# Down projections of a gated MLP as seven quadrant products instead of eight

**Trace summary.** One profiled execution on the slowest core, in us unless ns is written; L12 is line 12 of the kernel. 1 busy time (PEld: TensorE's weight loads), 2 busy tenths in 40 slices (PEclk: granted clock), 3 DMA queues, 4 the chain that ended last, 5 costly groups with the idle time before them and its releaser, 6 DMA issues.

```text
span 2022.7 us, 24656 instructions
## 1 busy us (share of the span) xinstructions
PE 2000.8 (99%) x9316; PEld 1651.8 (82%) x9316; DVE 1236.0 (61%) x1701; ACT 914.1 (45%) x1411; POOL 341.6 (17%) x238
## 2 busy tenths in 40 slices
PE   8999999999999999999999999999999999999999
PEld 8988667887888888888888888888788888888887
DVE  5288884599777777534535245449877777753433
ACT  6234666646545555423435522344554555532321
POOL 0022101252232222000102000225322222200000
PEclk9999999999999999999999999999999999999999
DMA  5111000412523322444444211142253233244344
GB/s 175 30 43 31 28 17 17 161 41 84 177 68 89 94 68 70 169 147 141 146 146 120 68 42 32 52 146 63 68 172 94 68 89 92 78 151 148 141 143 175
DMA packets 193647, 196.50 MB, mean 97 GB/s; under 512 B 32768, under 2 KB 147968, under 8 KB 193536
## 3 DMA queue, kind: packets, MB, share of 16 engines
q1 hardware_dynamic: 193392, 194.81, 30.7%
q10 hardware_dynamic: 144, 0.21, 0.0%
HBM read 159.33 MB, written 35.65 MB: 96 GB/s over the span
## 4 chain that ended last, share of the span: by engine, by line
PE 83%; issue 12%; DVE 4%; ACT 1%; POOL 0%; POOLq 0%; ACTq 0%; DVEq 0%
PE bank L798 21%; PE bank L799 21%; PE bank L800 21%; PE bank L553 4%; PE bank L554 4%; PE bank L555 4%; PE bank L655 1%; PE bank L656 1%; PE bank L657 1%; PE bank L739 1%; PE bank L719 1%; DVE bl L1467 1%; PE bank L706 1%; PE bank L936 1%; PE bank L708 0%
## 5 line engine op out<-in xcount | busy, mean ns | idle before, releaser
L798 PE MATMUL bank<-bh,spl 128*128 128x512 f32 x1064 | 414.9, 390 | 4.6 <-DVE spl L1467 4.4
L800 PE MATMUL bank<-bh,spl 128*128 128x512 f32 x1064 | 414.0, 389 | 0.0
L799 PE MATMUL bank<-bl,spl 128*128 128x512 f32 x1064 | 413.9, 389 | 0.0
L798 PE MATMUL bank<-hid_h,down_h 128*128 128x512 f32 x704 | 273.9, 389 | 0.0
L799 PE MATMUL bank<-hid_l,down_h 128*128 128x512 f32 x704 | 273.9, 389 | 0.0
L800 PE MATMUL bank<-hid_h,down_l 128*128 128x512 f32 x704 | 273.9, 389 | 0.0
L1467 DVE TENSOR_TENSOR hid_l<-hid_w,hid_h 128x1024 fp32r<-128x1024 f32 x88 | 107.8, 1225 | 269.5 <-ACT hid_h L1350 269.5
L798 PEld LDWEIGHTS bank<-bh,spl 128*128 128x128 f32 x1064 | 199.7, 188 | 50.0 <-issue 6.7
L800 PEld LDWEIGHTS bank<-bh,spl 128*128 128x128 f32 x1064 | 199.7, 188 | 41.7
L799 PEld LDWEIGHTS bank<-bl,spl 128*128 128x128 f32 x1064 | 199.7, 188 | 40.9
L1350 ACT ACTIVATE hid_h<-hid_w 128x1024 fp32r<-128x1024 f32 x88 | 93.2, 1060 | 297.8 <-DMA down_w<-w_down 297.8
(11 more groups left out here) (225 smaller groups left out, 3724.3 us busy)
## 6 DMA issues: line engine op xcount, KB each, us to landing
raw<-w_up SPq DMA_DIRECT2D x88, 512.0 KB, 5.3
hid_w<-hidden_kept SPq DMA_DIRECT2D x88, 512.0 KB, 3.4
hidden_kept<-hidden SPq DMA_DIRECT2D x88, 256.0 KB, 2.3
down_w<-w_down SPq DMA_DIRECT2D x88, 256.0 KB, 3.7
x_kept<-x SPq DMA_DIRECT2D x16, 512.0 KB, 6.5
x<-x_kept SPq DMA_DIRECT2D x16, 512.0 KB, 8.9
gws<-w_in SPq DMA_DIRECT2D x32, 256.0 KB, 3.2
qws<-w_qkv SPq DMA_DIRECT2D x24, 256.0 KB, 3.8
```

Of the source, the lines that this page charges most:

```text
L798: mm(out, wh, ah, start=first, stop=False, skip_group_check=True)
L799: mm(out, wh, al, start=False, stop=False, skip_group_check=True)
L800: return mm(out, wl, ah, start=False, stop=last, skip_group_check=True)
```

**Timings so far.**

| what | value |
|---|---|
| time, median of 3 runs | 2023.79 us (2023.43 to 2226.2) |
| span of the profiled execution | 2022.7 us |
| PE busy | 2000.8 us (99%), 9316 matmuls |
| DVE busy | 1236.0 us (61%) |
| ACT busy | 914.1 us (45%) |
| POOL busy | 341.6 us (17%) |
| DMA, mean over the span | 97 GB/s, 196.50 MB |
| chain that ended last | PE 83%, issue 12%, DVE 4%, ACT 1% |

**Task.**

```python
def conv_gated_ffn(h, w_up, conv_w, conv_b, w_down):
    a = h @ w_up
    ...
    gate, val = jnp.split(a, 2, axis=-1)
    return (jax.nn.silu(gate) * val) @ w_down
```

**Change tried.** The hidden tiles and the rows of `w_down` are taken in 11 pairs. In each pair the hidden tiles of the two inputs are quadrants B (row: which tile of the pair; column: which input), and the halves of the weight rows are quadrants A. Seven products P1 to P7 replace the eight. A step is one product of one pair: 4 output tiles x 3 matmuls, with 128 x 512 of weights and 128 x 512 of hidden values in one 128 x 1024 buffer. There are 77 steps per layer. Two products at a time run over all 11 pairs, one in the low four banks and one in the high four; P6, P3 and P7 accumulate on top of what their banks hold. After a product's last pair DVE adds its four banks to one or two quadrants of `x` (`flush`, eight times four additions). The sums of quadrants (2, 3 and 3 per pair in three stages) are made by POOL out of three slots that are loaded again for each stage; a ring of six buffers holds the split operands. P2 needs no sum and has loads of its own. In the gating layer the order in which `x` is taken, and two places where statistics are made, move with it.

```diff
-NSWEEP = 2
-NTILE = NSWEEP * FT
+NPAIR = FT // 2
+STEPS = ([(P1, i) for i in range(3)]
+         + [step for i in range(NPAIR) for step in ([(P5, i), (P1, i + 3)] if i + 3 < NPAIR else [(P5, i)])]
+         + [(o, i) for i in range(NPAIR) for o in (P6, P3)]
+         + [(P7, 0), (P4, 0)] + [(o, i) for i in range(1, NPAIR) for o in (P4, P7)]
+         + [(P2, i) for i in range(NPAIR)])
+LOW_BANKS = (P1, P6, P7)
+RD = 6
+NSLOT = 3
+NGROUP = 3 * NPAIR
+SUMS = (2, 3, 3)
+FLUSH = ((P1, 0, 1), (P5, 4, 0), (P6, 0, 0), (P3, 0, 0), (P4, 4, 1), (P7, 4, 0), (P7, 4, 1), (P2, 0, 1))
...
+            def slot_load(layer, g):
+                stage, i = g // NPAIR, g % NPAIR
+                if g == 0:
+                    sp.wait_ge(sp_lo, layer * NENT + POS[NUP - 2, P4] + 1)
+                elif g < NSLOT:
+                    sp.wait_ge(prod, layer * NENT + POS[NUP - 1, P1] + 1)
+                else:
+                    was, p = (g - NSLOT) // NPAIR, (g - NSLOT) % NPAIR
+                    sp.wait_ge(d_sum, summed(layer, was, p, SUMS[was]))
+                    last = (AT[P1, p], AT[P3, p], max(AT[P4, p], AT[P7, p]))[was]
+                    sp.wait_ge(d_lo, layer * NSTEP + last + 1)
+                hidden_kept_up_to(layer, 2 * i + (1 if stage else 0))
+                a, b, c = ffn_mem[layer]["slot"][g % NSLOT]
+                quads = (((a[:, 0], B11), (a[:, 1], W11), (b[:, 1], B12), (b[:, 0], W21), (c[:], W22)),
+                         ((a[:, 0], B22), (c[:], W11), (a[:, 1], W12)),
+                         ((b[:, 0], B21), (a[:, 0], B11), (b[:, 1], W22)))[stage]
+                for to, name in quads:
+                    if g == 2 and name == B12:
+                        sp.wait_ge(c_add, adds_before(layer, NUP - 1) + ADD_C22[NUP - 1])
+                    to, source = quad(layer, to, name, i)
+                    sp.dma_start(to, source).then_inc(d_ld[g % NSLOT], 16)
...
-                tile_load(layer, 2)
-                tile_load(layer, 3)
+                slot_load(layer, 2)
                 store(layer, NUP - 1)
-                for n in range(4, NTILE):
-                    tile_load(layer, n)
+                for g in range(NSLOT, NGROUP):
+                    slot_load(layer, g)
+                for i in range(NPAIR):
+                    pair_load(layer, i)
...
+            def down_step(layer, n):
+                o, i = STEPS[n]
+                high, low = ffn_mem[layer]["tile"][n % RD]
+                h0, x0 = layer * NUP, layer * NFLUSH
+                pe.wait_ge(d_lo, layer * NSTEP + n + 1)
+                if n in (0, AT[P5, 0]):
+                    pe.wait_ge(hid, (h0 + NUP - 1 + (n > 0)) * 2)
+                    pe.wait_ge(cv_done, (h0 + NUP - 1 + (n > 0)) * 4)
+                for j in range(4):
+                    if i == 0 and o in (P6, P3, P7, P4, P2):
+                        pe.wait_ge(x_add, x0 + 4 * (P6, P3, P7, P4, P2).index(o) + j + 1)
+                    last = triple(bank[:, j + (0 if o in LOW_BANKS else 4)], high[:, 1, j * P:(j + 1) * P],
+                                  low[:, 1, j * P:(j + 1) * P], high[:, 0], low[:, 0],
+                                  i == 0 and o in (P1, P5, P4, P2), i == NPAIR - 1)
...
+                def step_hi(n):
+                    o, i = STEPS[n]
+                    if o == P1:
+                        act.wait_ge(d_ld[i % NSLOT], slot_landed(layer, i))
+                    elif o == P2:
+                        act.wait_ge(d_pair_ld[i % NSLOT], pair_landed(layer, i))
+                    else:
+                        stage, count = {P5: (0, 2), P6: (1, 2), P3: (1, 3), P4: (2, 1), P7: (2, 3)}[o]
+                        act.wait_ge(d_sum, summed(layer, stage, i, count))
+                    if n >= RD:
+                        step_done(act, layer, n - RD)
...
+                    A(mem["tile"][n % RD][0][:], step_source(layer, n)[:], ACT.Copy).then_inc(d_hi, 1)
...
+                def down_sums(g):
+                    stage, i = g // NPAIR, g % NPAIR
+                    a, b, c = mem["slot"][g % NSLOT]
+                    t, w = mem["kept"][i][:, 0], mem["kept"][i][:, 1]
+                    pool.wait_ge(d_ld[g % NSLOT], slot_landed(layer, g))
+                    if stage == 0:
+                        pool.wait_ge(prod, w0 + (POS[NUP - 1, P7] + 1 if i < 4 else NENT))
+                        G.tensor_tensor(t, b[:, 1], a[:, 0], ALU.subtract).then_inc(d_sum, 1)
+                        G.tensor_tensor(w, b[:, 0], c[:], ALU.add).then_inc(d_sum, 1)
...
```

More of the change, by code:

```diff
@@ L93 @@
 NADD = 4 * PLAIN + 3 * NWIN
-NSWEEP = 2
-NTILE = NSWEEP * FT
-GROUPS = tuple((4 * w + m, s) for w in range(NSWEEP) for s in range(NS) for m in range(4))
+NPAIR = FT // 2
[4 more added lines that the diff above has]
+         + [(P2, i) for i in range(NPAIR)])
+NSTEP = len(STEPS)
+AT = {step: n for n, step in enumerate(STEPS)}
+ENDS = [n for n, (o, i) in enumerate(STEPS) if i == NPAIR - 1]
+LOW_BANKS = (P1, P6, P7)
+RD = 6
+NSLOT = 3
+NGROUP = 3 * NPAIR
+LANDS = (5, 3, 3)
+SUMS = (2, 3, 3)
+NSUM = NPAIR * sum(SUMS)
+SPLIT_3 = AT[P2, 0]
+FLUSH = ((P1, 0, 1), (P5, 4, 0), (P6, 0, 0), (P3, 0, 0), (P4, 4, 1), (P7, 4, 0), (P7, 4, 1), (P2, 0, 1))
+BEFORE = {3: 2, 5: 1, 6: 4, 7: 0}
+NFLUSH = 4 * len(FLUSH)
+NEXT_EARLY = [SPLIT_3 - 14 + 2 * i for i in range(4)]
+NEXT_SQ = [SPLIT_3 + 1 + i for i in range(4)]
+NEXT_LATE = [SPLIT_3 + 6 + i for i in range(4)]
+NEXT = tuple((m0 + j, s, 4 * f + j + 1) for m0, s, f in ((0, 0, 3), (4, 0, 5), (4, 1, 6), (0, 1, 7)) for j in range(4))
 ADD_C11 = tuple(2 if j == PLAIN else 1 for j in range(NUP))
@@ L209, in build @@
             tile = []
[L210 to L218, removed]
+            for q in range(RD):
+                hi_at = d_at + (16 + 8 * q) * KB
+                tile.append((place(f"down_h{n}{q}", [P, 2, S], F32R, hi_at)[0],
+                             place(f"down_l{n}{q}", [P, 2, S], F32R, hi_at + 4 * KB)[0]))
+            slot = []
+            for q, (p01_at, p23_at, q4_at) in enumerate(
+                    ((r_at + 24 * KB, r_at + 28 * KB, r_at + 32 * KB), (d_at, d_at + 4 * KB, d_at + 8 * KB),
+                     (d_at + 10 * KB, sumsq_at, d_at + 14 * KB))):
+                slot.append((place(f"slot_a{n}{q}", [P, 2, S], F32, p01_at)[0],
+                             place(f"slot_b{n}{q}", [P, 2, S], F32, p23_at)[0],
+                             place(f"slot_c{n}{q}", [P, S], F32, q4_at)[0]))
+            kept_at = [u_at + (16 + 4 * i) * KB for i in range(4)] + [u_at + (48 + 4 * i) * KB for i in range(4)] \
+                + [r_at + 4 * i * KB for i in range(3)]
+            kept = [place(f"kept{n}{i}", [P, 2, S], F32, at)[0] for i, at in enumerate(kept_at)]
+            pair = [place(f"pair{n}{q}", [P, 2, S], F32, r_at + (12 + 4 * q) * KB)[0] for q in range(NSLOT)]
+            ffn_mem.append(dict(raw=raw, spl=spl, sums=sums, bh=bh, bl=bl, yg=yg, hb=hb, dg=dg, tile=tile,
+                                slot=slot, kept=kept, pair=pair))
         t1, u2 = rstd[:, 0], rstd[:, 1]
@@ L297, in build @@
         h_st = [sem(f"h_st{s}") for s in range(NS)]
-        d_ld = [sem(f"d_ld{q}") for q in range(4)]
+        d_ld = [sem(f"d_ld{q}") for q in range(NSLOT)]
+        d_pair_ld = [sem(f"d_pair_ld{q}") for q in range(NSLOT)]
+        d_sum = sem("d_sum")
         d_hi = sem("d_hi")
@@ L380, in raw_landed, with step_done, slot_landed, lands @@
             return 32 * (layer * NUP // 2 + j // 2 + 1)
+        def step_done(eng, layer, n):
+            ends = sum(e < n for e in ENDS)
+            if n in ENDS:
+                eng.wait_ge(d_mm, 4 * (layer * len(ENDS) + ends + 1))
+            else:
+                eng.wait_ge(d_used, layer * (NSTEP - len(ENDS)) + n - ends + 1)
+        def slot_landed(layer, g):
+            def lands(last):
+                return sum(LANDS[h // NPAIR] for h in range(g % NSLOT, last + 1, NSLOT))
+            return 16 * (layer * lands(NGROUP - 1) + lands(g))
+        def pair_landed(layer, i):
+            return 32 * (layer * len(range(i % NSLOT, NPAIR, NSLOT)) + i // NSLOT + 1)
+        def summed(layer, stage, i, count):
+            return layer * NSUM + NPAIR * sum(SUMS[:stage]) + SUMS[stage] * i + count
+        def step_source(layer, n):
+            mem, (o, i) = ffn_mem[layer], STEPS[n]
+            if o == P2:
+                return mem["pair"][i % NSLOT]
+            if o in (P5, P6):
+                return mem["kept"][i]
+            stage = {P1: 0, P3: 1, P7: 2, P4: 2}[o]
+            return mem["slot"][(stage * NPAIR + i) % NSLOT][1 if o == P4 else 0]
         NPASS = 4
@@ L458, in store, with quad @@
                     sp.dma_start(hidden[layer, j, :, s], ffn_mem[layer]["hb"][:, s]).then_inc(h_st[s], 16)
[L460 to L473, removed]
+            def quad(layer, to, name, i):
+                which, k, half = name
+                if which == "B":
+                    return to, hidden[layer, k + 2 * i, :, 1 - half]
```

(137 more changed lines are left out.)

41 lines of the change are left out of this document (22 added, 19 removed).

**Forecast.** TensorE was taken as the bound: 264 matmuls fewer at 0.2257 us save 59.6 us, and stalls cost 7 us in each of two layers. 2023.8 - 59.6 + 2 x 7 = 1978 us, 8 times in 10 between 1964 and 1995.

**After the run.** Run time went down by 1.7%.

The changed kernel takes 1988.49 us (median of 4 runs, 1987.9 to 1989.86) against 2023.79 us before (median of 3 runs): a ratio of 0.9826, 95% interval 0.9811 to 0.984, so 35.3 us faster. A fourth run of the kernel before, 2226.2 us, lay in a slower state and is in neither the median nor the ratio.

The account below looks back on a forecast made before the run.

Parts of the forecast that it names:

- the row's 389 ns: Down projection's matmul row in the profile: 389 ns is one matmul's time in the pipeline, not its pitch of 0.2257 us.
- 7 us per layer for stalls at the start of the stage: Start of each down stage: 5.5 us of stall for the fourth load plus 1.5 us for the first eleven groups.
- The chance of 0.66: Whole kernel: chance 0.66 of being faster by over 2%, below 1983.3 us; within 2% 0.30, slower by over 2% 0.04.
- the other 1.5 us: First eleven groups of a layer's down stage: 1.5 us more, as they ask for 242 GB/s where 142 GB/s moves.
- a too-slow queue: Eight later groups: at about 150 GB/s each takes 8.7 us, not 5.4, some 27 us per layer; no separate chance.
- All of that fits: Beside TensorE's 2.71 us step: splits of 1.06 and 1.23 us, and GpSimd's sums, 2.6 to 4 us of 5.4, fit.

**Why the prediction was right, and where its sum was off.**

A step is one of the seven products for one pair of hidden tiles: 12 matmuls on operands that ScalarE and VectorE have split. A slot holds the five quadrants that are loaded for a pair, and the last hidden tile is the one that the up projection finishes, and stores, while the down stage starts.

**The gain.** The kernel became 35.3 us faster. 264 of 9316 matmuls fell away, which at 0.2257 us from start to start is 59.6 us, and 24.3 us of that were given back, nearly all in the first steps of the two down stages: TensorE waited 17.0 us there for split operands and lost about 6 us more in matmuls at the lower clock. That the row's 389 ns is not what a removed matmul is worth held: 264 x 0.389 = 103 us could not have been had. With the waits at the start of the down stages taken away the kernel took 1968.39 us against 2023.88, a gain of 55.5 us, 4.1 us short of the 59.6; TensorE's waits in the down stages of that run (2.7 us for additions to `x`, 0.8 us for splits) are most of the 4.1. That pitch times the count is what the change is worth on TensorE is therefore shown.

**The loss.** The prediction took off 7 us per layer for stalls at the start of the stage and came to 1978 us; the trace showed 10.7 us in the first layer and 12.3 in the second, and the time was 1988.5, inside the range of 1964 to 1995. The chance of 0.66 was put on a gain over 2%; the gain was 1.74%. One mechanism was named rightly: the loads of the fourth slot stand behind the last hidden store on the queue, and TensorE reaches that step too early. The prediction let these loads land at about 838 us, with the step wanted at 835; they landed at 840.2, with the step wanted at 833.7 (822.84 plus 48 matmuls), so that this stall was 8.9 us and not 5.5 (2.45 of it fell on the step before). Moving those loads ahead gave 8 us (1980.55). Of the other 1.5 us, charged to the rate of the transfers, no wait showed anything, so the sum came as near as it did in part by an error that went the other way. Three things were left out of the term:

- The third step's split waits for all five quadrants of its slot though it reads two, and stands on ScalarE and VectorE ahead of the last hidden tile's own work. The tile, its store and the fourth step come late with it. A semaphore of its own for the two quadrants took the fourth step's wait from 2.45 to 0.4 us, and the time, with this edit alone, to 1980.85. Moving the loads ahead without it made that slot later, and the fourth step's wait grew to 3.98 us.
- One split buffer lies over the last hidden tile, so a step waits for the store to land. With the loads ahead and the semaphore, the store lands 6.5 us after its issue in place of 2.2, and with an exchange of two buffers, which left one of them over the tile, the time stuck at 1977.04. With five buffers, none over the tile, 8.7 us more went; this edit was not run alone.
- At the start of the down stages every gap of TensorE of 3.6 us or more, in all these runs, was followed, at once or within 1.6 us, by some 7 to 14 matmuls at 0.43 us in place of 0.227; so was the changed kernel's gap of 2.76 us in the second layer, and its gap of 2.45 us in the first was not. That is an estimated 1.5 to 3 us a gap that no wait shows: about 6 us of the 24.3 in the changed kernel.

**Why the old schedule hid this.** Before, four tiles were loaded ahead of the last hidden store. They fed 96 matmuls, 21.8 us from 824.2 to about 846 us, while the last hidden tile was finished and stored. After, four steps feed 48 matmuls, 10.9 us from 822.84 to 833.7, and the same chain of last tile, store and reload has half the cover. The fifth tile of the old kernel also waited for its load, but its split was done at 842.1 us, and TensorE waited for nothing:

```profile
839.19 1.06 ACT L1350 ACTIVATE hid_h<-hid_w 128x1024 fp32r<-128x1024 f32 x1 [7.72 <-DMA down_w<-w_down]
```

In the changed kernel the fifth step's split was done at 842.6, at nearly the same time. This cover was argued from the two traces; no run changed the number of steps ahead.

**The transfers.** The prediction charged 1.5 us per layer for the rate of the first stage and made a too-slow queue the strongest way to a slower kernel, 2030 us. The rate was no limit: with the loads ahead, the semaphore and the five buffers the queue moved 325 GB/s at a 0.95 share, and TensorE was busy for 26.59 of those 27 us.

**GpSimd.** "All of that fits" was wrong in its prices and right in its effect. The prediction took 1.3 us per sum and 1.23 us per split; beside each other the sums of the second and third stage took 1.5 to 2.2 us in the mean and the splits 1.86. Three sums of the second stage, 2.19 + 2.18 + 1.53 = 5.9 us, are longer than the two steps' 5.4, and GpSimd was busy for 62.22 of 63 us. TensorE still didn't wait, since GpSimd starts that stage with a lead: its first sum there begins at 875.0 us, an estimated 18 us before TensorE comes to the stage (at 893, counted in matmuls), and the eleven pairs use up some 5 us of that. With those sums cut to an eighth of their columns the kernel took 1986.31 us, and 1978.97 with the loads ahead and two buffers exchanged, against 1988.49 and 1978.89 with whole sums.

**What to carry to other kernels.**

Price a removed matmul by its pitch, and then look at the seams: a stage that needs fewer matmuls per loaded buffer also hides less of the transfers around it. Before the first steps of a stage, list for each buffer what it overwrites and which semaphore it waits for; a wait for bytes that the step doesn't read, or for the store of a tile that lies under its buffer, cost more here than bandwidth or the sums. Mending one of them moved the wait to another step: with the loads ahead the kernel took 1980.6 us, with two buffers exchanged as well 1978.9, with the semaphore on top 1977.0, three medians that the intervals hardly part. Nearly half of the 20 us came only when no buffer lay over the tile.

**What the runs showed of the hardware.**

GpSimd and VectorE slow each other. GpSimd's sum of two 128x512 operands takes 1.29 us when nothing holds it up, and 2.27 when VectorE at the same time makes one subtraction of 128x1024 operands in SBUF after the other; that subtraction goes from 1.21 to 2.32 us. From the changed kernel's timelines of GpSimd and of VectorE:

```profile
820.21 1.29 POOL L2202 TENSOR_TENSOR kept<-slot_b,slot_a 128x512 f32<-128x512 f32 x1
...
861.56 2.27 POOL L2202 TENSOR_TENSOR kept<-slot_b,slot_a 128x512 f32<-128x512 f32 x1
```

```profile
1769.84 1.21 DVE L1591 TENSOR_TENSOR down_l<-kept,down_h 128x1024 fp32r<-128x1024 f32 x1
...
1794.74 2.32 DVE L1591 TENSOR_TENSOR down_l<-kept,down_h 128x1024 fp32r<-128x1024 f32 x1
```

The Trainium skill, in "SBUF — State Buffer", section "Who interferes with whom", says that a VectorE instruction with two SBUF inputs contends with a GpSimd one that reads SBUF, and that the port pair which the two share is an exclusive lock; these rows agree, as both come near the sum of the two (1.29 + 1.21 = 2.50 us), and as a subtraction that VectorE began at 820.78 us, during the fast sum shown, took 1.81 us.

In the first layer the last hidden store (256 KB a transfer) took 2.1 to 2.4 us from issue to landing with no load issued in the 9 us ahead of it, 3.7 to 4.2 where it was issued 1.4 us after the last of fifteen loads of 256 KB on the same queue, and 5.8 to 6.6 where it came right behind the last of them.
